# Layer 1's input and output weights cast in eight pieces, new key/value rows stored in one transfer a tile, and the second fold three slots later

**Profile.** One profiled execution on the slowest core, in us unless ns is written; L12 is line 12 of the kernel. 1 busy time (PEld: TensorE's weight loads), 2 busy tenths in 40 slices (PEclk: granted clock), 3 DMA queues, 4 the chain that ended last, 5 costly groups with the idle time before them and its releaser, 6 DMA issues.

```text
span 2883.6 us, 49970 instructions; the slowest of 8 cores (2848.7 to 2883.6 us)
## 1 busy us (share of the span) xinstructions
PE 2632.0 (91%) x14676; PEld 1296.4 (45%) x14676; DVE 1451.9 (50%) x3454; ACT 1399.2 (49%) x3354; POOL 748.1 (26%) x915
## 2 busy tenths in 40 slices
PE   1468999998999999999899899999999999988997
PEld 0234444443444444445455454444444444443456
DVE  0455364554546464535363647364746565564423
ACT  0345454544545454545454556455645455554433
POOL 2212423121131312132212132322223232322211
PEclk8679999999999999999899999999999999999999
DMA  9007897878856564767555434343434334352446
GB/s 191 10 1 113 151 208 158 215 169 195 190 160 182 139 181 130 202 161 209 178 176 172 140 125 147 125 147 124 142 132 148 123 125 154 124 154 70 154 147 226
DMA packets 158644, 432.42 MB, mean 150 GB/s; under 512 B 26208, under 2 KB 58848, under 8 KB 157408
## 3 DMA queue, kind: packets, MB, share of 16 engines
q1 hardware_dynamic: 134688, 358.70, 38.3%
q0 software_dynamic: 23696, 70.53, 16.1%
HBM read 446.33 MB, written 78.77 MB: 182 GB/s over the span
## 4 chain that ended last, share of the span: by engine, by line
PE 75%; DMA 7%; DVE 6%; issue 5%; POOL 3%; SPq 2%; ACT 2%; DVEq 0%; POOLq 0%; ACTq 0%
PE ps_all L799 26%; PE ps_all L785 26%; PE ps_all L918 8%; PE ps_all L829 6%; PE ps_all L817 3%; DMA s_wdn<-dn_bf 3%; POOL s_acc L1462 2%; PE ps_all L879 2%; DMA s_h<-xT 2%; DVE s_stat L1324 1%; PE ps_all L866 1%; DMA s_wdn<-w_dn 1%; PE ps_all L895 1%; DVE s_P L1202 1%; DVE s_xm L1220 1%
## 5 line engine op out<-in xcount | busy, mean ns | idle before, releaser
L799 PE MATMUL ps_all<-s_aT,s_wdn 128*128 128x512 bf16 (+3 forms) x4608 | 1018.7, 365 | 47.0 <-DMA s_wdn<-dn_bf 25.6
L785 PE MATMUL ps_all<-s_xm,s_wup 128*128 128x512 bf16 (+3 forms) x4608 | 1021.7, 364 | 23.6 <-DVE s_xm L1220 7.1
L1354 DVE TENSOR_TENSOR s_h<-s_h,ps_all 128x512 f32<-128x512 f32 (+3 forms) x720 | 462.5, 645 | 926.8 <-PE ps_all L799 748.5
L1127 ACT ACTIVATE ps_all<-ps_all 128x512 f32<-128x512 f32 (+3 forms) x576 | 317.2, 551 | 745.6 <-PE ps_all L785 745.3
L799 PEld LDWEIGHTS ps_all<-s_aT,s_wdn 128*128 128x128 bf16 x4608 | 443.4, 98 | 512.7 <-issue 85.5
L785 PEld LDWEIGHTS ps_all<-s_xm,s_wup 128*128 128x128 bf16 x4608 | 442.6, 98 | 483.1 <-issue 62.9
L1462 POOL TENSOR_TENSOR s_acc<-s_acc,s_sq 128x512 f32<-128x512 f32 (+3 forms) x270 | 319.1, 1182 | 254.0 <-ACT s_sq L1049 232.4
L1131 ACT ACTIVATE s_aT<-ps_all 128x512 bf16<-128x512 f32 (+3 forms) x576 | 323.9, 562 | 54.1 <-ACT ps_all L1127 1.8
L1049 ACT ACTIVATE s_sq<-s_h 128x512 f32<-128x512 f32 (+3 forms) x360 | 209.8, 592 | 248.1 <-DVE s_h L1354 122.2
L1462 POOL TENSOR_TENSOR s_acc<-s_sq 128x512 f32<-128x512 f32 (+3 forms) x45 | 53.1, 1179 | 846.9 <-ACT s_sq L1049 846.9
L1106 ACT ACTIVATE s_P<-ps_all,s_stat 128x256 bf16<-128x256 f32 x520 | 239.1, 479 | 25.9 <-DVE s_stat L1331 25.6
(11 more groups left out here) (123 smaller groups left out, 1807.0 us busy)
## 6 DMA issues: line engine op xcount, KB each, us to landing
s_wup<-up_bf SPq DMA_DIRECT2D x248, 512.0 KB, 3.8
s_wdn<-dn_bf SPq DMA_DIRECT2D x248, 512.0 KB, 4.7
s_wup<-w_up POOLq DMA_DIRECT2D x40, 512.0 KB, 9.6
s_wdn<-w_dn POOLq DMA_DIRECT2D x40, 512.0 KB, 11.5
s_h<-xT SPq DMA_DIRECT2D x40, 256.0 KB, 18.4
h_mid<-s_h SPq DMA_DIRECT2D x40, 256.0 KB, 10.0
s_h<-h_mid SPq DMA_DIRECT2D x40, 256.0 KB, 4.3
yT<-s_h SPq DMA_DIRECT2D x20, 512.0 KB, 3.2
```

The source lines that it names most:

```text
L785: r = pe.matmul(ps_t[u.bank][:, 0:g.n - g.c0], lhsT=wup_t[p % 3][:, k, (i % 2) * 128:(i % 2) * 128 + 128], rhs=x[:, k, g.c0:g.n], start=(k ...
L799: r = pe.matmul(ps_t[u.bank][:, 0:g.n - g.c0], lhsT=wdn_t[p % 3][:, fc, (c % 2) * 128:(c % 2) * 128 + 128], rhs=aT_t[S // 8 % 2][:, fc, 0: ...
L1127: act.activation(out=x, in_=x, func=AF.Relu).then_inc(A_RL, 1)
L1354: dve.tensor_tensor(out=h, in0=h, in1=ps_t[u.bank][:, 0:g.n - g.c0], op=ALU.add).then_inc(FREE[u.bank], 1)
```

**Old kernel.**

| what | value |
|---|---|
| median of 3 runs | 3022.16 us |
| lowest and highest run | 2892.73 and 3296.86 us |
| profiled execution's own time | 2885.12 us |
| its span (slowest core, 1) | 2883.6 us |
| spans of the 8 cores | 2848.7 to 2883.6 us |
| TensorE (PE) busy | 2632.0 us, 91% |
| VectorE, ScalarE, GpSimd busy | 50%, 49%, 26% |
| share of TensorE in the chain that ended last | 75% |
| share of transfers (DMA) in that chain | 7% |

**Computes.**

```python
for l in range(DEPTH):
    q, k, v, u = _project(hp, ln1[l], w_in[l])
    q = _rope(q, pos_p)
    k = _rope(k, pos_p)
    a = _prompt_attention(q, k, v, attn_sinks[l])
    pm = _pool_mix(u, pos_p, L, pool_w[l], pool_scale[l])
    hp = hp + jnp.einsum('bte,ed->btd', jnp.concatenate([a, pm], axis=-1), w_out[l])
    hp = hp + _mlp(hp, ln2[l], w_up[l], w_down[l])
    pk.append(k[:, -WINDOW:])
    pv.append(v[:, -WINDOW:])
    ...
    # the sample tokens go the same way, with cached keys and values
    sk.append(jnp.concatenate([cache_k[l].astype(k.dtype), k], axis=1)[:, -WINDOW:])
    sv.append(jnp.concatenate([cache_v[l].astype(v.dtype), v], axis=1)[:, -WINDOW:])
```

**Modification.** The float32-to-bfloat16 casts of layer 1's `w_in` and `w_out` are issued as four pieces each instead of one transfer each, in the same slots of one cast per two pairs of products; so there are 40 casts instead of 34, and each cast of an MLP weight comes six places later. The new key and value rows of a sample tile go out in one transfer instead of 32, and those of a prompt tile in one instead of two, into a new output from which the host takes them apart; the copied old cache rows have outputs of their own. The planner's due slots of the fold change from 8..11 to 11..14.

```diff
--- before.py
+++ after.py
@@ -347,7 +347,7 @@
             out.append((20 + 0.3 * c, ("nx", g, 2, c)))
         out.append((19, ("rs", g, 2)))
         if g.m == 0:
-            out += [(8 + f, ("fd", g.l, f)) for f in range(4)]
+            out += [(11 + f, ("fd", g.l, f)) for f in range(4)]
         return out
 
     def bank(self, b):
@@ -527,7 +527,7 @@
                 extra.append((at["dn", 2 * p], 2, ("sd", p)))
             if g.l == 0 and 3 <= g.m <= 7:
                 k = 8 * (g.m - 3) + q // 2
-                if q % 2 == 0 and k < 34:
+                if q % 2 == 0:
                     extra.append((at["dn", 2 * p + 1], 3, ("cvt", k)))
         for l in range(L):
             for d in range(2):
@@ -573,7 +573,7 @@
                 outs += 1
                 t.o = outs
                 t.kvf_before = kvf
-                kvf += 512 if t.kind == "S" else 32
+                kvf += 16
         self.h_end, self.kvf_end = h, kvf
 
 
@@ -611,11 +611,10 @@
     rope_d = dt_in("rope", [128, 18, 32])
     rcount_d = dt_in("rcount", [128, 4, 16])
     yT_d = dt_out("yT", [128, 8, NTOK])
-    nkp = dt_out("nkp", [L, 2, 128, 128])
-    nvp = dt_out("nvp", [L, 2, 128, 128])
+    nkv = dt_out("nkv", [L, 3, 128, 256])
     nppT = dt_out("nppT", [L, 2, 128, 4, 15])
-    nks = dt_out("nks", [L, 16, 128, 128])
-    nvs = dt_out("nvs", [L, 16, 128, 128])
+    oks = dt_out("oks", [L, 16, 120, 128])
+    ovs = dt_out("ovs", [L, 16, 120, 128])
     npsT = dt_out("npsT", [L, 128, 4, 15, 16])
     up_d = dt_tmp("up_bf", [L, NP, 128, 2048], BF16)
     dn_d = dt_tmp("dn_bf", [L, NP, 128, 2048], BF16)
@@ -732,7 +731,8 @@
     def landed_dn(p):
         return (C_WDN if cast_in(p // NP, p % NP) else D_WDN)[p % 3]
 
-    converts = [(win_d, w_in[1]), (wout_d, w_out[1])]
+    converts = [(win_d[:, k:k + 2], w_in[1, :, k:k + 2]) for k in range(0, 8, 2)]
+    converts += [(wout_d[:, k:k + 2], w_out[1, :, k:k + 2]) for k in range(0, 8, 2)]
     for p_ in range(NP):
         converts.append((up_d[1, p_], w_up[1, p_]))
         converts.append((dn_d[1, p_], w_dn[1, p_]))
@@ -1624,13 +1624,7 @@
 
         def new_rows(t):
             sp.wait_ge(V_KF, t.o)
-            if t.kind == "P":
-                sp.dma_start(out=nkp[t.l, t.seq], in_=kvf_t[:, 0:128]).then_inc(D_KVF, 16)
-                sp.dma_start(out=nvp[t.l, t.seq], in_=kvf_t[:, 128:256]).then_inc(D_KVF, 16)
-                return
-            for s_ in range(16):
-                sp.dma_start(out=nks[t.l, s_, 120:128, :], in_=kvf_t[8 * s_:8 * s_ + 8, 0:128]).then_inc(D_KVF, 16)
-                sp.dma_start(out=nvs[t.l, s_, 120:128, :], in_=kvf_t[8 * s_:8 * s_ + 8, 128:256]).then_inc(D_KVF, 16)
+            sp.dma_start(out=nkv[t.l, 2 if t.kind == "S" else t.seq], in_=kvf_t[:]).then_inc(D_KVF, 16)
 
         def load_up(p):
             i, q = p // NP, p % NP
@@ -1643,7 +1637,7 @@
                 b = NP * stored_in(q) + q
                 sp.wait_ge(D_SUP[b % 3], plan.dma["su", b])
             else:
-                cvt_done(sp, 2 + 2 * q)
+                cvt_done(sp, 8 + 2 * q)
             sp.dma_start(out=wup_t[p % 3][:].rearrange("p k n -> p (k n)"), in_=up_d[l, q]).then_inc(landed_up(p), 16)
 
         def load_dn(p):
@@ -1657,7 +1651,7 @@
                 b = NP * stored_in(q) + q
                 sp.wait_ge(D_SDN[b % 3], plan.dma["sd", b])
             else:
-                cvt_done(sp, 3 + 2 * q)
+                cvt_done(sp, 9 + 2 * q)
             sp.dma_start(out=wdn_t[p % 3][:].rearrange("p k n -> p (k n)"), in_=dn_d[l, q]).then_inc(landed_dn(p), 16)
 
         for c in range(8):
@@ -1715,21 +1709,23 @@
             elif k == "win1":
                 u = use[plan.last_in][-1]
                 sp.wait_ge(FULL[u.bank], u.k + 1)
-                cvt_done(sp, 0)
+                for i in range(2, 4):
+                    cvt_done(sp, i)
                 sp.dma_start(out=win_t[:, 0:4, 0:768], in_=win_d[:, 0:4, 0:768]).then_inc(D_WIN[1][0], 16)
                 sp.dma_start(out=win_t[:, 4:8, 0:768], in_=win_d[:, 4:8, 0:768]).then_inc(D_WIN[1][1], 16)
                 sp.dma_start(out=win_t[:, :, 768:1280], in_=win_d[:, :, 768:1280]).then_inc(D_WIN[1][2], 16)
             elif k == "wout1":
                 u = use["op", groups[len(GROUPS[0]) - 1], 7][0]
                 sp.wait_ge(FULL[u.bank], u.k + 1)
-                cvt_done(sp, 1)
+                for i in range(6, 8):
+                    cvt_done(sp, i)
                 sp.dma_start(out=wout_t[:], in_=wout_d).then_inc(D_WOUT[1], 16)
             elif k == "cache":
                 la, d = s[1], s[2]
                 if d == 0:
-                    sp.dma_start(out=nks[la, :, 0:120, :], in_=ck[la, :, 8:128, :]).then_inc(D_OUT, 16)
+                    sp.dma_start(out=oks[la], in_=ck[la, :, 8:128, :]).then_inc(D_OUT, 16)
                 else:
-                    sp.dma_start(out=nvs[la, :, 0:120, :], in_=cv[la, :, 8:128, :]).then_inc(D_OUT, 16)
+                    sp.dma_start(out=ovs[la], in_=cv[la, :, 8:128, :]).then_inc(D_OUT, 16)
         for i in range(NH):
             sp.wait_ge(D_H[i], plan.h_end[i])
         sp.wait_ge(D_KVF, plan.kvf_end)
...
```

More of the change, by code:

```diff
@@ L1793 @@
     y_sample = np.concatenate([a[16 + 2 * SEQ:].reshape(16, 8, D) for a in y], 0)
-    nkp = np.concatenate([R[c]["nkp"] for c in range(NCORES)], 1).reshape(L, 16, 128, 2, 64)
-    nvp = np.concatenate([R[c]["nvp"] for c in range(NCORES)], 1).reshape(L, 16, 128, 2, 64)
+    nkp = np.concatenate([R[c]["nkv"][:, :2, :, :128] for c in range(NCORES)], 1).reshape(L, 16, 128, 2, 64)
+    nvp = np.concatenate([R[c]["nkv"][:, :2, :, 128:] for c in range(NCORES)], 1).reshape(L, 16, 128, 2, 64)
     npp = np.concatenate([R[c]["nppT"].transpose(0, 1, 4, 3, 2).reshape(L, 2, 15, 512) for c in range(NCORES)], 1)
-    nks = np.concatenate([R[c]["nks"] for c in range(NCORES)], 1).reshape(L, 128, 128, 2, 64)
-    nvs = np.concatenate([R[c]["nvs"] for c in range(NCORES)], 1).reshape(L, 128, 128, 2, 64)
+    new = [R[c]["nkv"][:, 2].reshape(L, 16, 8, 256) for c in range(NCORES)]
+    nks = np.concatenate([np.concatenate([R[c]["oks"], new[c][..., :128]], 2) for c in range(NCORES)], 1).reshape(L, 128, 128, 2, 64)
+    nvs = np.concatenate([np.concatenate([R[c]["ovs"], new[c][..., 128:]], 2) for c in range(NCORES)], 1).reshape(L, 128, 128, 2, 64)
     nps = np.concatenate([R[c]["npsT"].transpose(0, 4, 3, 2, 1).reshape(L, 16, 15, 512) for c in range(NCORES)], 1)
```

**Effect.** Faster: a run takes 0.61% less time than it did.

| what | before | after |
|---|---|---|
| profiled execution's own time | 2885.12 us | 2866.57 us |
| span of the slowest core | 2883.6 us (core 1) | 2865.0 us (core 0) |
| spans of the 8 cores | 2848.7 to 2883.6 us | 2847.7 to 2865.0 us |
| median of all runs on this chip | 2960.56 us (8 runs) | 2866.47 us (8 runs) |

The changed kernel takes 0.9939 of the time before, with an interval of 0.9916 to 0.9962. Some runs on either side were disturbed, which moves the median of before; the ratio leaves them out. Measured a second time, the ratio is 0.9938 (0.9924 to 0.9952). At 2866.5 us that is a gain of 17.6 us (2866.5 / 0.9939 = 2884.1).

What follows compares the result with a forecast made beforehand. TensorE was taken to bound the kernel, so removed gaps save time. Terms of 18, 12 and 5 us sum to 35 us (1.2%), from a level between 2885 and 2893 us to 2855 us; range 2825 to 2965 us.

Steps and rivals of the forecast that it cites:

- the six further casts: Casts added by splitting w_in and w_out: claimed to fall into a group that had room for them, with no cost counted.
- another term: The rows term: layer 1's w_in load, at 330 GB/s in the first sample tile's stretch, stays, so 12 us were counted.
- Casts: 18 us forecast: At layer 1's w_in and w_out casts: pieces land in about 9 us, covered by the prefetch; some 18 us go.
- Rows: 12 us forecast: At the two sample tiles: 32 small stores on SyncE's queue precede weight loads; 12 us gained of about 15.
- Fold: 5 us forecast: At layer 1's fold: TensorE's 4.2 us wait for w_out goes three slots later; 5 us with the clock.
- The strongest way to slower: Each of eight pieces holds weight loads 12.8 us, 102 us where some 16 us were; time about 2940 us.

**Why the prediction was half right: the late casts took back about half of what the pieces gave.**

The prediction summed three gains to 35 us, 18 from the casts in pieces, 12 from storing the new rows at once and 5 from the later fold, and named 2855 us; the kernel gained 17.6 us and took 2866.5 us, inside the range but half of the forecast. Direction and mechanism of the first two terms were right. The main cause of the shortfall is a step that the prediction took in one sentence: that the six further casts fall into a group that had room for them. They had none, and that cost some 9 us. The rest of what is missing is the fold, which gave nothing, and some 4 us by which the term of the casts was too high.

**Where the late casts fall.** Splitting two transfers into eight makes 40 casts of 34, and at one cast per two pairs of products the last six come into the group in which layer 0's sample tile is worked and layer 1's `w_in` is loaded. In the kernel before, the DMA share of the stretch from 1360 to 1380 us was already 1.07, with 330 GB/s moved; the prediction had that row in hand and used it for another term. After the change four casts are issued between 1343 and 1372 us on the slowest core, and TensorE's waits for weights and cached values from 1300 to 1425 us rise from 2.8 to 5.7 us on the mean core.

With the 40 casts spread over the stretch that held 34, everything else as in the change, the kernel took 0.9908 of the time before instead of 0.9939, some 9 us less (0.0031 x 2884 us), and those waits were 1.0 us. The intervals (0.9890 to 0.9926; 0.9916 to 0.9962, and 0.9924 to 0.9952 in a second measurement of the change) overlap a little, so of these 9 us the sign is safer than the size. Without the single store of the rows the effect is larger and plain: the pieces with late casts took 1.0040 of the time before, slower than no change, and the pieces without late casts 0.9956, some 24 us apart.

The profiled executions, one of each kernel, show the same stage by stage. Every core makes 720 additions to the residual in the same order (VectorE, L1354 of the kernel before), so the time between two of these additions can be set beside that of the kernel before, core by core. The bounds are the first additions after 600, 900, 1300, 1425, 2500 and 2640 us on core 1 of the kernel before; the figures are us against the kernel before, as a mean over the eight cores:

| kernel | casts, 600 to 900 us | sample tile of layer 0, 1300 to 1425 us | sample tile of layer 1, 2500 to 2640 us |
|---|---|---|---|
| changed; measured again | -13.3; -13.0 | +6.6; +6.5 | -3.2; -3.2 |
| changed, casts denser | -13.9 | +0.5 | -3.2 |
| rows in one store alone | +0.7 | -3.6 | -3.8 |
| pieces alone, last six casts late | -13.3 | +21.0 | +2.0 |
| pieces alone, casts denser | -13.7 | +3.6 | +1.9 |

The late casts cost the mean core 6.1 us beside the single store (6.6 against 0.5) and 17.4 us beside the 32 stores (21.0 against 3.6). The denser spacing moved all 40 casts, not the last six alone, and whether late casts would cost as much without the load of `w_in` beside them was not tried.

**Why the same casts cost 24 us with the small stores and 9 us without.** The stores stand in SyncE's queue, which issues in a fixed order, and the late casts share the DMA engines with that queue's transfers (DMA share 0.99 from 1360 to 1380 us on core 1 with the pieces alone). With 32 stores of rows, 15 us of issuing, ahead of them, the loads of `w_in`, residual and weights start late and bunched. Already in the kernel before the queue then stood 5.63 us at one store on core 1 (3.7 to 5.6 us over the cores). With the late casts beside them it stands 9.91 us at that store and 7.73 us at one load before it reaches the next down weights, which land after 20.31 us (10.56 us with the pieces but no late cast; a median of 4.7 us over the kernel before), and TensorE waits 26.9 us at a stretch on the worst core. With one store the loads of `w_in` are issued earlier: in the changed kernel from 1327.79 us on core 1, with the first late cast at 1339.30 us, where with the pieces alone they are issued from 1350.46 us and the late cast at 1351.90 us; the queue then stands 0.36 us at the store and 5.48 us at the load. That the queue's order turns the crowd into long waits is read from these traces; no run changed the order alone. So the parts of the change don't add: casts alone +11.6 us, rows alone -12.1 us, together -17.6 us.

The Trainium skill, "DMA: Bandwidth & Descriptors", section "Issuing engines are not separate DMA queues", says that transfers started by different engines run on the same 16 DMA engines and interleave. These traces agree: with casts on GpSimd's queue beside it, a load on SyncE's queue landed after 20.31 us, and after 10.56 us without them.

**Casts: 18 us forecast.** The mechanism was right: the wait at the whole casts, 12.8 us at its longest, fell to none on any core, and TensorE was busy for 45.00 of 45 us at full clock there. The size was somewhat high even without late casts: beside the single stores the pieces brought 14.4 us when none ran late ((0.9958 - 0.9908) x 2889 us), and 12.7 us beside the 32 stores. The forecast read the slowest core, whose wait was 15.8 us, while the mean core's was 10.9 us. That core did gain 19.4 us there, the mean core 13.3 us; the time is set by whichever core is slowest, and when one core's long wait goes, another's span is the end. With the late casts the pieces brought 5.5 us ((0.9958 - 0.9939) x 2889 us).

**Rows: 12 us forecast.** Right in mechanism and size: the single store alone gave 12.1 us (interval 7.8 to 16.5 us), and the waits for weights at both sample tiles went from 2.8 and 2.6 us on the mean core to 0.0. Here the slowest core's waits, 6.1 and 4.8 us, were the better guide. In part that is luck: core 1, which the forecast read, gained 12.4 us at the two tiles, but the mean core 7.4 us, and the same reading of one core was too high for the casts.

**Fold: 5 us forecast.** Nothing, because nothing moved. TensorE's instructions are in the same order before and after, and the wait for `w_out` was 4.2 us on core 1 in both. The due slots 8..11 or 11..14 are not what places this fold: at the end of each group the planner flushes the steps of that group, and takes in steps of the next one that could run earlier; the fold belongs to the next group, needs only the last output projection of the group before, and is pulled ahead of its slot. That stands in the planner's code, which the prediction did not follow. Held back to its slots, the fold no longer waited for `w_out`, but then for VectorE's scaling of the pooling weights, 3.9 to 4.1 us on every core, and the kernel took 0.9951 of the time before. Counted between the same additions as above, it was 4.0 us better up to 1425 us and 7.9 us worse from there to 2500 us than the changed kernel, so the term would have been worth nothing even had the fold moved as far as its slots.

**The strongest way to slower** was that each piece holds the weight loads as the whole cast had, for about 2940 us. No piece of `w_in` or `w_out` did. The casts that hurt were the last ones, of MLP weights, unchanged in size and only later. The 2940 us take the casts' gain off twice: 102 us in place of 16, with the other two terms of 17 us, make about 2958 us from a level of 2889.

**What stays open.** The wait for VectorE at the sample tile, 4.3 us with 34 casts, was 6.1 us in every kernel with 40, late or not, on all cores alike, and takes 1.8 us of the gain. VectorE waited there for GpSimd, 2.5 us after the change and 0.8 us before. In the kernels with late casts GpSimd idles 1.9 us between two loads, and in those with denser casts 1.5 us, on every core and for nothing that the profile shows; neither the kernel before nor the one with the rows alone has that gap. What makes it was not tried.

**What to carry to other kernels.**

When a transfer is split, count where the added pieces end, not only where the large one was: each later item of the queue moves, and the last ones may land in the busiest stretch of the kernel. A queue's small stores and another queue's bulk transfers can cost more together than apart: here the late casts cost 9 us beside one store and 24 us beside 32, so two changes to the same stretch are to be priced with and without each other. A gain read on the slowest core alone can be too high, as another core may be the next to end last. And before a gain is put down for a new due date in a planner, see in the order of the instructions whether the step moves at all.

**What the runs showed that was not expected.**

- The casts alone made the kernel slower by 0.4%, though they removed a wait of 10.9 us on the mean core: the late ones added 17 us of waits for weights on the mean core (2.8 to 19.7 us) in one stretch of 125 us.
- A DMA issue on SyncE's queue, 0.32 us for most weight loads, took 9.91 us (the pooling store) and 7.73 us (a residual load) in that stretch, and held all that was behind it. In the kernel before, the same two took 5.63 and 1.42 us.
- GpSimd idled 1.9 us in the middle of its program, at the same place on all eight cores, only in kernels with the added casts (1.5 us, one transfer earlier, where none of the casts came late); the cause is open.
